# Two-layer hybrid attention block: the order of the latent pairs and of the step between the layers, and who adds the probabilities in the first four pairs

### What does this kernel compute?

```python
DEPTH, D_MODEL, SEQ, CTX_LEN = 2, 1024, 512, 256   # 6 tiles of 128 tokens: 2 context, 4 latent
for each layer:
    hl = layer_norm(xl) * (1 + sc_l) + sh_l         # hc likewise, from the context tokens
    z = h @ w_in                                    # q, k, v of three families, gates
    # 20 maps of attention: 6 gqa heads, 8 differential maps, 6 latent (mla) heads
    p = softmax(q @ k.T * scale)                    # latent queries: all 768 keys; context: 256
    o = p @ v
    # mla: q and k come from low-rank parts (@ w_uq, @ w_ukv), 32 columns of q are rotated
    y = (concat(o_a, o_b, o_m) * silu(gates)) @ w_out
    x = layer_norm(ALPHA * x + gate * y) * ln_g + ln_b   # layer 1: latent tokens alone
```

### What was edited?

In pairs 0 to 3 the pool adds steps 1 to 3 and the vector engine adds steps 4 and 5; from pair 4 on the division stays (pool to step 4, vector engine step 5). The vector engine's sums of pairs 4 to 6 move from the next pair into their own pair, among the maxima. For the latent heads, ScalarE's high part and the vector engine's low part of the first head of a pair move into the next pair, and the two rotations come later in the pair. Between the layers, transposition, modulation and split of a tile run three tiles behind the output product instead of two; ScalarE modulates ahead of the next row except at the last tile, and the transposition of the last tiles is placed elsewhere in layer 1's first product.

```diff
@@ -152,7 +152,7 @@
 
 
 OUT_ORDER = [2, 3, 4, 5, 0, 1, 6, 7]
-LAG = 2
+LAG = 3
 
 
 def out_tiles(L):
@@ -214,7 +214,7 @@
     if kind == "xT" and L == 0:
         return (2 * use[2] + use[3]) % 7
     if kind == "xT":
-        return (2, 4, 6, 4, 0, 6)[out_tiles(L - 1).index(use[2])] + use[3]
+        return (2, 4, 6, 0, 6, 0)[out_tiles(L - 1).index(use[2])] + use[3]
     if kind == "hT" and use in turned_early(L):
         return 4 + turned_early(L).index(use) % 4
     if kind == "hT":
@@ -324,6 +324,13 @@
     if _L < DEPTH - 1:
         NORMS.append(("next", _L, out_tiles(_L)[-1]))
 N_NORM = count(NORMS)
+
+
+def pool_steps(p):
+
+    return 3 if p < 4 else 4
+
+
 PAIRS = [(L, p) for L in range(DEPTH) for p in range(NPAIR)]
 PN = {k: n for n, k in enumerate(PAIRS)}
 
@@ -337,6 +344,11 @@
 
     tiles = [(u, t) for u in range(2) for t in GROUPS[1]]
     return tiles + (["ctx"] if L < DEPTH - 1 else [])
+
+
+def sums_late(p):
+
+    return not 4 <= p < 7
 
 
 def head_pair(p):
@@ -397,8 +409,8 @@
 N_GATE = count(PAIRS)
 N_NORMED = count([(L, p) for L, p in PAIRS if pair_family(p) == "diff"])
 N_CTX = count([(L, p) for L, p in PAIRS if L < DEPTH - 1])
-N_POOL_SUM = count([(L, p, s, u) for L, p in PAIRS for s in range(1, 5) for u in range(2)])
-N_DVE_SUM = count([(L, p, u) for L, p in PAIRS for u in range(2)])
+N_POOL_SUM = count([(L, p, s, u) for L, p in PAIRS for s in range(1, pool_steps(p) + 1) for u in range(2)])
+N_DVE_SUM = count([(L, p, s, u) for L, p in PAIRS for u in range(2) for s in range(pool_steps(p) + 1, TILES)])
 ONES = (12, 13, 14)
 
 
@@ -630,8 +642,8 @@
 
             if step == "ctx":
                 eng.wait_ge(ring_filled, N_RINGB["d", L, p])
-            elif step == 5:
-                eng.wait_ge(dve_summed, N_DVE_SUM[L, p, u])
+            elif step > pool_steps(p):
+                eng.wait_ge(dve_summed, N_DVE_SUM[L, p, step, u])
             else:
                 eng.wait_ge(pool_summed, N_POOL_SUM[L, p, max(step, 1), u])
 
@@ -845,7 +857,7 @@
 
                 gs = range(2) if L < DEPTH - 1 else [1]
                 load_piece([q for q in PIECES if q[0] == "out" and q[1] == L][NRAW])
-                sp.wait_ge(dve_summed, N_DVE_SUM[L, NPAIR - 1, 1])
+                sp.wait_ge(dve_summed, N_DVE_SUM[L, NPAIR - 1, TILES - 1, 1])
                 sp.wait_ge(ring_filled, N_RINGB["d", L, NPAIR - 1])
                 if L:
                     sp.wait_ge(stored, 16 * len(GROUPS[1]))
@@ -997,19 +1009,22 @@
                     order = out_tiles(L - 1)
                     for ks in (range(NW), range(NW, begun)):
                         pe.wait_ge(w_lo, N_SLICE["in", L, c_, ks[-1]])
-                        for t in order[:2]:
+                        for t in order[:LAG - 1]:
                             pe.wait_ge(next_ready, N_NEXT[L, t])
                             for k in ks:
                                 product(k, t)
-                    turn_x(L, order[4])
-                    for n, t in enumerate(order[2:]):
+                        turn_x(L, order[LAG + int(ks[0] > 0)])
+                    pe.wait_ge(next_ready, N_NEXT[L, order[LAG - 1]])
+                    for k in range(begun):
+                        product(k, order[LAG - 1])
+                    for n, t in enumerate(order[LAG:]):
                         pe.wait_ge(next_ready, N_NEXT[L, t])
                         for k in range(begun):
                             mm = product(k, t)
                             if t == order[-1] and k < NW:
                                 mm.then_inc(w_used, 1)
-                        if n == 0:
-                            turn_x(L, order[5])
+                            if n == 0 and k == 0:
+                                turn_x(L, order[LAG + 2])
                 for k in range(begun, KD):
                     s = ("in", L, c_, k)
                     pe.wait_ge(w_lo, N_SLICE[s])
@@ -1211,7 +1226,7 @@
                     mm.then_inc(ring_filled, 1)
 
             def denominators(L, p):
-                pe.wait_ge(dve_summed, N_DVE_SUM[L, p, 1])
+                pe.wait_ge(dve_summed, N_DVE_SUM[L, p, TILES - 1, 1])
                 dst = ring_slot("d", L, p)
                 for u in range(2):
                     mm = nc.tensor.matmul(dst[32 * u:32 * u + 32, :], ones_c[:], total(L, p, u), start=True, stop=True)
@@ -1647,6 +1662,8 @@
                     exponent(L, p, 0)
                     if context:
                         copy_latents(L, p - 1)
+                    if head_pair(p + 2):
+                        mla_high(L, 2 * p + 4)
                     exponent(L, p, 1)
                     if context:
                         copy_context(L, p - 1)
@@ -1672,8 +1689,6 @@
                         split_block(L, "gqa2")
                     if context:
                         exponent(L, p, "ctx")
-                    if head_pair(p + 3):
-                        mla_high(L, 2 * p + 6)
 
                 copy_latents(L, NPAIR - 1)
                 if context:
@@ -1743,9 +1758,12 @@
                         for s in HELD:
                             split_w(s)
                     square_rows("new", L, ts[n])
-                    next_row(L, ts[n - 1])
-                    if n >= LAG:
-                        modulate_next(L + 1, ts[n - LAG])
+                    if n == len(ts) - 1:
+                        next_row(L, ts[n - 1])
+                    if n >= 3:
+                        modulate_next(L + 1, ts[n - 3])
+                    if n < len(ts) - 1:
+                        next_row(L, ts[n - 1])
                 square_rows("next", L, ts[-1])
                 next_row(L, ts[-1])
                 for t in ts[-LAG:]:
@@ -1912,7 +1930,7 @@
                         gate(L, p - 1)
                     if p < NPAIR:
                         sum_probs(L, p, 3)
-                    if p < NPAIR:
+                    if p < NPAIR and pool_steps(p) == 4:
                         sum_probs(L, p, 4)
                     if diff:
                         diff_root(L, p - 1)
@@ -2110,9 +2128,12 @@
 
             def sum_last(L, p, u):
 
-                dve.wait_ge(pool_summed, N_POOL_SUM[L, p, 4, u])
-                dve.wait_ge(p_ready, N_P["s", L, p, 5, u])
-                nc.vector.tensor_tensor(total(L, p, u), total(L, p, u), prob(L, p, 5, u), ALU.add).then_inc(dve_summed, 1)
+                dve.wait_ge(pool_summed, N_POOL_SUM[L, p, pool_steps(p), u])
+                for step in range(pool_steps(p) + 1, TILES):
+                    dve.wait_ge(p_ready, N_P["s", L, p, step, u])
+                    nc.vector.tensor_tensor(total(L, p, u), total(L, p, u), prob(L, p, step, u), ALU.add).then_inc(dve_summed, 1)
+                    if step < TILES - 1:
+                        dve.wait_ge(dve_summed, N_DVE_SUM[L, p, step, u])
 
             def output_rows(L, p):
 
@@ -2186,8 +2207,9 @@
                 for p in range(1, NPAIR + 1):
                     diff = (L, p - 1) in N_NORMED
                     if p == NPAIR - 1:
-                        sum_last(L, p - 1, 0)
-                        sum_last(L, p - 1, 1)
+                        if sums_late(p - 1):
+                            sum_last(L, p - 1, 0)
+                            sum_last(L, p - 1, 1)
                         for use in early[:2 * n]:
                             gated_lo(use)
                         output_rows(L, p - 1)
@@ -2200,8 +2222,11 @@
                         output_rows(L, p - 1)
                         continue
                     reduce_max(L, p + 1, 6)
-                    sum_last(L, p - 1, 0)
-                    sum_last(L, p - 1, 1)
+                    if sums_late(p - 1):
+                        sum_last(L, p - 1, 0)
+                        sum_last(L, p - 1, 1)
+                    if head_pair(p + 2):
+                        mla_low(L, 2 * p + 4)
                     reduce_max(L, p + 1, 7)
                     reduce_max(L, p + 1, 8)
                     output_rows(L, p - 1)
@@ -2211,20 +2236,22 @@
                     if head_pair(p + 2):
                         mla_low(L, 2 * p + 5)
                     reduce_max(L, p + 2, 1)
-                    if head_pair(p + 3):
-                        mla_rope(L, 2 * p + 6)
                     if p == 2:
                         split_last(L)
                     reduce_max(L, p + 2, 2)
                     reduce_max(L, p + 2, 3)
                     if head_pair(p + 3):
-                        mla_rope(L, 2 * p + 7)
+                        mla_rope(L, 2 * p + 6)
+                    if not sums_late(p):
+                        sum_last(L, p, 0)
                     reduce_max(L, p + 2, 4)
+                    if not sums_late(p):
+                        sum_last(L, p, 1)
                     reduce_max(L, p + 2, 5)
                     if diff:
                         diff_norm(L, p - 1)
                     if head_pair(p + 3):
-                        mla_low(L, 2 * p + 6)
```

(1 more changed line is left out.)

### Where does the old version spend its time?

How to read it: one execution, slowest core, us unless ns; L and a number is a source line. 1 busy time by engine, 2 the same in 40 slices (tenths; PEclk the granted TensorE clock), 3 DMA queues, 4 the chain that set the end, 5 groups by cost and what they waited for, 6 DMA issues and landing times.

```text
span 984.1 us, 13272 instructions
## 1 busy us (share of the span) xinstructions
PE 927.3 (94%) x4607; PEld 662.0 (67%) x4607; DVE 567.6 (58%) x877; ACT 428.3 (44%) x873; POOL 510.8 (52%) x429
## 2 busy tenths in 40 slices
PE   4699999999999999999999799999999999889996
PEld 2378866889746665665677679888974555455584
DVE  4427524333587679962228738567257668884336
ACT  2512212423556466655335942234344545555432
POOL 2125523324496656565446427455448875466572
PEclk9799999999999999999999989999999999899999
DMA  9965354213523200010452202323351311011252
GB/s 360 334 203 188 136 193 146 65 48 81 138 60 80 67 17 18 17 66 1 148 189 91 73 23 78 91 71 96 76 130 41 74 41 29 5 41 42 70 187 86
DMA packets 44570, 95.84 MB, mean 97 GB/s; under 512 B 9501, under 2 KB 16505, under 8 KB 42457
## 3 DMA queue, kind: packets, MB, share of 16 engines
q1 hardware_dynamic: 44504, 95.00, 31.2%
HBM read 71.33 MB, written 4.21 MB: 77 GB/s over the span
## 4 chain that ended last, share of the span: by engine, by line
PE 75%; DVE 13%; DMA 3%; ACT 3%; POOL 3%; issue 2%; SPq 1%; POOLq 0%; ACTq 0%; DVEq 0%
PE banks L944 14%; PE banks L946 13%; PE banks L945 13%; PE banks L1176 11%; PE banks L1198 9%; PE banks L1151 5%; DVE negmax L2080 3%; DMA area_g<-in_w_ada_dram 2%; PE banks L955 2%; PE banks L1217 2%; PE banks L1210 1%; DVE area_b L2089 1%; DVE area_b L2090 1%; DVE area_b L2115 1%; PE banks L1049 1%
## 5 line engine op out<-in xcount | busy, mean ns | idle before, releaser
L1805 POOL TENSOR_TENSOR w_split<-w_raw,w_split 128x512 fp32r<-128x512 f32 (+4 forms) x121 | 144.9, 1205 | 227.0 <-ACT w_split L1440 227.0
L944 PE MATMUL banks<-w_split,area_a 128*128 128x512 f32 (+3 forms) x606 | 229.7, 379 | 4.1 <-issue 3.4
L946 PE MATMUL banks<-w_split,area_a 128*128 128x512 f32 (+3 forms) x606 | 222.7, 367 | 0.0
L945 PE MATMUL banks<-w_split,area_a 128*128 128x512 f32 (+3 forms) x606 | 222.3, 367 | 0.0
L2080 DVE TENSOR_REDUCE negmax<-banks 128x1 f32<-128x768 f32 x160 | 148.5, 950 | 62.8 <-PE banks L1151 62.3
L1440 ACT ACTIVATE w_split<-w_raw 128x512 fp32r<-128x512 f32 (+4 forms) x121 | 68.4, 580 | 205.0 <-PE banks L946 198.5
L1548 ACT ACTIVATE area_z<-banks 128x512 f32<-128x512 f32 x196 | 109.2, 599 | 77.5 <-PE banks L1176 73.6
L944 PEld LDWEIGHTS banks<-w_split,area_a 128*128 128x128 f32 x606 | 114.6, 189 | 35.0 <-issue 20.6
L1176 PE MATMUL banks<-area_a 97*128 97x512 f32 (+4 forms) x448 | 129.3, 401 | 1.3 <-ACT area_z L1548 1.1
L946 PEld LDWEIGHTS banks<-w_split,area_a 128*128 128x128 f32 x606 | 114.4, 189 | 16.5
L945 PEld LDWEIGHTS banks<-w_split,area_a 128*128 128x128 f32 x606 | 114.8, 189 | 13.0
(11 more groups left out here) (209 smaller groups left out, 1471.8 us busy)
## 6 DMA issues: line engine op xcount, KB each, us to landing
area_g<-in_w_ada_dram SPq DMA_DIRECT2D x16, 1024.0 KB, 5.5
w_raw<-in_w_in_dram SPq DMA_DIRECT2D x32, 512.0 KB, 3.7
area_g<-in_w_ada_dram SPq DMA_DIRECT2D x16, 512.0 KB, 5.2
w_raw<-in_w_out_dram SPq DMA_DIRECT2D x16, 512.0 KB, 4.4
area_a<-parts SPq DMA_DIRECT2D x72, 96.0 KB, 2.1
area_a<-parts SPq DMA_DIRECT2D x30, 192.0 KB, 3.6
area_b<-in_x_dram SPq DMA_DIRECT2D x8, 512.0 KB, 9.7
w_raw<-in_w_in_dram SPq DMA_DIRECT2D x8, 352.0 KB, 4.0
```

What stands on the lines that cost most here:

```text
L944: nc.tensor.matmul(dst, a[0], b[0], start=first, stop=False)
L945: nc.tensor.matmul(dst, a[0], b[1], start=False, stop=False)
L946: return nc.tensor.matmul(dst, a[1], b[0], start=False, stop=last)
L1805: op = nc.gpsimd.tensor_tensor(lo, raw, hi.bitcast(F32), ALU.subtract)
```

### How fast was the old version?

| | |
|---|---|
| time, median of 3 runs | 986.19 us (985.79 to 989.9) |
| time of the profiled execution | 986.01 us, span 984.1 us |
| TensorE busy | 927.3 us (94%) |
| VectorE busy | 567.6 us (58%) |
| ScalarE busy | 428.3 us (44%) |
| GpSimd busy | 510.8 us (52%) |
| chain that ended last | PE 75%, DVE 13% |

### What happened to the run time?

Slower: a run takes 1.5% more time than it did.

The changed kernel took 1001.18 us (median of 6 runs, 999.03 to 1005.05) against 985.8 us of the kernel before beside it: a ratio of 1.0153, 95% interval 1.0126 to 1.018. It is slower by 15.4 us, where 5.8 us were forecast.

What follows compares the result with a forecast made beforehand. The prediction took the kernel to be bound by TensorE, busy for 94% of the span. It summed 986.2 + 11.6 - 3 - 1.5 = 993.3 us, set 992 us as later waits make up some stalls, range 983 to 1002.

Steps and rivals of the forecast that it cites:

- the division of the additions in pairs 0 to 3: Pairs 0 to 3 of each layer: four vector additions a pair instead of two stall TensorE, +11.6 us in all.
- the two reorderings: Latent pairs 4 to 6 and the step between the layers: forecast gains of -3 us and -1.5 us.
- The mechanism named: Pairs 0 to 3: four additions after the next pair's seventh maximum end after the denominators' start, a stall of 1.7 us.
- The rate of an addition: Vector engine, pairs 0 to 3: two more additions at the same 1.18 us each, less if the pool is idler.
- Layer 1: First four pairs of layer 1: 1 us of stall a pair, as more value products cover it.
- Layer 0: First four pairs of layer 0: 1.9 us of stall a pair, 7.6 us in all, from two largely simultaneous holds.
- the direct one: Pairs 0 to 3, layer 0: denominators wait for additions that end at 342.4 instead of 340.03, a stall of 1.7 us.
- The one through the eight rotating tiles: Layer 0: step 1's second exponential waits for step 4's tile, now read by the third vector addition; scores wait some 2 us.
- TensorE never rests in these pairs: First pairs of layer 0: TensorE, busy for 94% of the whole span, was said never to rest there.
- The latent pairs: Pairs 4 to 6: summing inside their own pair mostly removes 4.5 us of denominators' waits; -3 us.
- The step between the layers: Between the layers: splits may come 1.5 us earlier, shortening TensorE's 5.6 us wait for the last held weight slice; -1.5 us.
- The strongest way named for the other side: Whole kernel: additions beside an idle pool hide at half the time, reorderings pay fully, 980 us; faster by over 0.5%: 0.1.

### Why the prediction had the right side and less than half the loss

The main cause is the division of the additions in pairs 0 to 3, as forecast: put into the kernel before alone it cost 21.4 us (1009.73 against 988.38 us), while the two reorderings alone gave 9.0 us (979.35 us). The two parts come to 12.4 us where 15.4 were measured (1001.18 against 985.8); multiplied, their ratios give 1.0129, at the lower end of the measured 1.0153 (1.0126 to 1.018). The mechanism named was the right one, four vector additions between a maximum and the denominators that need them. The term that failed is its size: +11.6 us in the forecast, 21.4 measured. The two reorderings were put at -4.5 us and alone gave 9.0. This second error hides a part of the first, and that the time still lies inside the stated range of 983 to 1002 us, at its upper end, is in part luck.

- **The rate of an addition was mis-sized.** The forecast took 1.18 us for each of four, the mean of two in one pair of layer 0, which was a mix of a free one (0.68 us) and a hindered one (1.76 us). In layer 1 the first took 0.68 us and the next three 1.64 to 1.76 us, because the pool was adding the next pair's tiles at the same time: 5.72 us for four, where 4.7 were forecast. With one wait that keeps the pool from adding until the vector engine has finished, the four took 2.73 us and the whole kernel 978.46 us, 22.7 us below the changed kernel. Collision with the pool is thus what makes the extra additions expensive in layer 1. This agrees with the Trainium skill, "SBUF — State Buffer", section "Who interferes with whom": a vector instruction with two SBUF inputs contends with a GpSimd instruction that reads SBUF. In the trace the pool's addition slows as well, from about 1.26 us to about 1.7 us.
- **Layer 1 was put at 1 us a pair, less than layer 0, and was the worse one.** The forecast argued that more value products cover the wait there. TensorE stood 10.4 us in four waits before the denominators, 2.6 us each. The cover did not suffice for 5.7 us of additions behind a maximum, whereas in layer 0, where the pool began 1.5 us later than the vector engine, three of the four were free, the four took 3.7 us, and the denominators did not wait at all.
- **A term was missing: TensorE's clock.** After these gaps the granted clock was 0.91, 0.79 and 0.81 in stretches that had 1.00, 1.00 and 0.93 before, and the same matmuls were busy for 9.2 us longer, more than the 6.9 us of added idle time. With three extra products in each gap, enough to fill it, the clock stayed at 1.00 and the kernel took 993.15 us, 8.0 us less (10.8 us by the ratios to the kernel before, 1.0044 and 1.0153), though the vector engine was as late as ever. So of the 18 us lost in layer 1's first pairs about half is clock. The forecast charged waits alone and no slower matmuls. The Trainium skill, "TensorE: Matmul & The Clock Gate", section "What's actually happening", describes two states, 1.2 and 2.4 GHz, set by how busy the engine has been; the trace agrees: eight value products took 3.28 us there against 1.94 us.
- **Layer 0 was put at 7.6 us and lost 4.6.** Of the two holds that the forecast named there, the direct one, denominators that wait for the sums, did not come (four additions in 3.7 us). The one through the eight rotating tiles, where the next pair's exponentials wait for a tile that the vector engine now reads last, was right: in those pairs ScalarE waited 8.2 us for vector additions against 0.5 before, and TensorE's scores waited 3.1 us for exponentials, for which they had not waited before. With the pool quiet 3.5 us of the loss were still there; with the additions of pairs 1 to 3 made in their own pair, 0.7 us. The forecast charged nearly 2 us a pair; it was about 1.2, half of it idle time (2.2 us grew to 4.6 over the pairs) and half longer busy time (80.7 to 82.9 us). The statement that TensorE never rests in these pairs was not exact: it stood idle for 2.2 of 82.9 us before the change.
- **The latent pairs: side right, -3 us too small.** The kernel before with their order alone took 981.93 us against 987.54, 5.6 us less. The denominators' wait for the sums did go, but the larger part lay in layer 1, where TensorE's idle time over three pairs fell from 7.7 to 3.3 us and the clock no longer dropped (63.5 us busy against 68.2). In layer 0 the same order gave nothing. In the changed kernel only 5 us of it are seen, as its clock was still down when it entered those pairs (0.81 up to 846.03, and 0.92 in the stretch behind it).
- **The step between the layers: -1.5 us forecast, -1.7 us in the trace.** The wait of 5.6 us for the last held weight slice became one of 6.7 us for the split of the second tile, at no cost to the sum.

The strongest way named for the other side, additions that hide at half the time and reorderings that pay in full at 980 us, is near what the kernel does with the pool held back (978.46 us). That no such wait stands in the changed kernel was in the diff; the collision at the head of the next pair could have been read from the pool's rows of layer 1. Before the change already, two pool additions there began 0.3 us after the vector engine's (796.81) and took 3.16 us together (timeline of POOL before):

```profile
797.15 3.16 POOL L1853 TENSOR_TENSOR area_b<-area_z,late_bias 128x512 f32<-128x512 f32 x2 [3.40 <-ACT late_bias L1548]
```

### What carries over to other kernels?

Before moving elementwise work from the pool to the vector engine, look at what the pool runs at the moment the work lands, and price each two-input operation at its hindered rate (here 1.7 us against 0.69); one wait that lets the short, urgent chain go first turned this change from a loss of 15 us into a gain of 10 (978.46 us against 988.38). That gain is the reorderings' own, which alone gave 979.35 us: the move of the additions is made harmless by the wait, and no run shows that it pays. Price a stall of a saturated TensorE with the clock behind it: here, in layer 1's first pairs, 6.9 us of added idle time brought 9.2 us of slower matmuls. When a change has several parts that pull apart, run each alone: here a loss of 21 us hid a gain of 9.

### What did the runs show of the hardware that was not expected?

The collision is not always turn by turn. In the run with the orders alone (four pool steps again) two vector additions at the head of layer 1 took 7.07 us together, while the pool ran one operation after another (DVE timeline, then the pool's of the same run):

```profile
745.37 7.07 DVE L2134 TENSOR_TENSOR w_raw<-w_raw,late_bias 128x512 f32<-128x512 f32 x2
```

```profile
745.13 1.27 POOL L1876 TENSOR_TENSOR parts<-area_b,parts 128x512 fp32r<-128x512 f32 x1
746.35 2.50 POOL L1871 TENSOR_TENSOR w_raw<-area_z 128x512 f32<-128x512 f32 x2
748.81 2.48 POOL L1871 TENSOR_TENSOR w_raw<-w_raw,area_z 128x512 f32<-128x512 f32 x2
```

The pool's five ran at 1.24 to 1.27 us, nearly unhindered, until 751.29. The first of the two vector additions was let through only then: it took 6.47 us, to 751.84, and the second 0.68 us. In the changed kernel both slowed each other (1.64 to 1.76 us for the vector engine against some 1.7 us each for the pool). What decides between the two patterns was not tried. TensorE waited 4.6 us for that sum, the longest of its waits of this kind in this run:

```profile
PE banks L1232 <- DVE w_raw L2134: 4.9, 2, 4.6
```

A gap ahead of the denominators does not always bring the clock down: the changed kernel's first one in layer 1 (2.6 us, before 756.11) was followed by a stretch at 1.00, the later ones by 0.91 and 0.79.
